# An encoder layer on eight cores: key weights loaded in halves, halo and memory sums in steps, and cross attention's blocks in another order

## The diff under test

- Start: both pieces of key weights are loaded in two halves of the columns each. TensorE goes over chunks 0 to 3 for both key heads chunk by chunk once the front halves are there; the sync engine issues the second x pair after the first front half.
- Halo: the reduction over 16 chunks on VectorE becomes three additions on GpSimd and four accumulating ones products on TensorE; the 16 products of halo, gain and root on VectorE become 16 scaled copies on ScalarE and one wide multiplication on VectorE.
- Memory: the halving sum of squares on GpSimd, before in one piece after the queries, becomes seven additions of 512 columns, six of them between the query heads, and the ones products take two parts.
- Windowed attention: of 16 units two, not three, start beside the queries (steps 0 and 2), the rest at steps 4 to 23.
- Output projection: the read of x for the residual is held from chunk 6 on until the weight piece of output block 5 has landed.
- Cross attention: the first two query products are done together in parts; four output blocks of the first half stand around the last unit's turn and value; the sum for the next root comes after output block 9, not 7; scaling of the second half's h3 comes ahead of the first silus on ScalarE; more of the second half's chunks are normalised by GpSimd.
- Second feed forward: the sums of squares are spread over steps 2 to 24, with the root at step 28 (before 2 to 18 and 22), and the scalings over 31 to 59 (before 25 to 57).

The diff, cut to its core:

```diff
--- before.py
+++ after.py
@@ -155,7 +155,7 @@
 
     at = {}
     for u in range(16):
-        t = u * (nslots - 5) // 15
+        t = 2 * u if u < 2 else 4 + (u - 2) * (nslots - 9) // 13
         for d, phase in ((0, "score"), (1, "weigh"), (3, "turn"), (4, "value")):
             at.setdefault(t + d, []).append((-d, u, phase))
     return {t: [(phase, u) for _, u, phase in sorted(lst)] for t, lst in at.items()}
@@ -179,8 +179,8 @@
 OUT_RING.home = "c"
 CO = [(hf, c) for hf in range(2) for c in range(16)]
 CO_RING = SquareRing([(hf, "dve" if c % 8 == 1 or hf and c > 11 else "pool") for hf, c in CO], 8, closed=(15,))
-POOL_NORM = (8, 11, 14)
-DVE_NORM = [c for c in range(16) if c not in POOL_NORM]
+POOL_NORM = ((8, 11, 14), (3, 6, 9, 12, 15))
+DVE_NORM = [[c for c in range(16) if c not in POOL_NORM[hf]] for hf in range(2)]
 PASSES = ((0, 0, 512), (1, 0, 256), (1, 256, 256))
 FINAL_POOL = ((1, 3, 5, 7, 9, 11, 13, 15), (1, 3, 5, 7, 9, 11, 13, 15), (1, 4, 7, 10, 12, 14))
 LAST_PAIRS = 7
@@ -199,9 +199,9 @@
     return plan
 
 
-SUMS_AT = [spread(3, 55), spread(2, 18)]
-ROOT_AT = (58, 22)
-SCALE_AT = spread(25, 57)
+SUMS_AT = [spread(3, 55), spread(2, 24)]
+ROOT_AT = (58, 28)
+SCALE_AT = spread(31, 59)
@@ -693,13 +693,16 @@
         for hf in range(2):
             sums.append(take("R", 0, hf))
             pin("R", 0, hf)
-        for g in range(2):
-            pe.wait_ge(*landed[g])
-            for k in range(4):
+        for k in range(4):
+            for g in range(2):
+                pe.wait_ge("w front", g)
                 keys_step(keys, wk, 0, k, (g,))
         square_pair(sums[0], 0, 0)
         for k in range(4, 16):
-            keys_step(keys, wk, 0, k)
+            for g in range(2):
+                if k >= 8:
+                    pe.wait_ge(*landed[g])
+                keys_step(keys, wk, 0, k, (g,))
             if k % 2:
                 square_pair(sums[0], 0, (k - 3) // 2)
@@ -750,15 +753,15 @@
             project(both("q", 0, h), columns_of("in", h), h_of, normal(0))
             spent()
             if h == 3:
-                token_sums(("RH",), [(m.accH, ("halo sum",))], 128)
+                token_sums(("RH",), [(m.sqH[:, 128 * i:128 * (i + 1)], ("halo sum", 2)) for i in range(4)], 128)
             if h == 4:
                 for g in range(2):
-                    project([("kh", g)], columns_of("in", 8 + g), lambda i, k: m.hH[:, k, :], lambda i, k: ("hh", k), N=128)
+                    project([("kh", g)], columns_of("in", 8 + g), lambda i, k: m.hH[:, k, :], lambda i, k: ("hh",), N=128)
                     spent()
                 attend(0, 0)
             if h == 6:
                 wv = [weights("v", q).rearrange("p (k c) -> p k c", c=256) for q in range(2)]
-                values(0, 4, wv, [lambda k: m.hH[:, k, :]], lambda j, k: ("hh", k))
+                values(0, 4, wv, [lambda k: m.hH[:, k, :]], lambda j, k: ("hh",))
                 spent(2)
             if h > 4:
@@ -874,6 +878,15 @@
             if hf == 1:
                 spent()
 
+        def first_queries():
+            out = [take("cq", it, u) for u in range(2)]
+            for u, ks in ((0, range(0, 13)), (1, range(0, 8)), (0, range(13, 16)), (1, range(8, 16))):
+                for k in ks:
+                    pe.wait_ge("h2", it, 0, k)
+                    mm = e.matmul(out[u], wq[u][:, k, :], m.hT[:, 0, k, :], start=k == 0, stop=k == 15, skip_group_check=True)
+                if k == 15:
+                    mm.then_inc(*made("cq", it, u))
+
         def scores(u):
@@ -903,21 +916,26 @@
                 mm = e.matmul(out, m.Vm[:, j, h * 128:(h + 1) * 128], m.PTc[:, u % 2, j, :], start=j == 0, stop=j == 1)
             mm.then_inc(*made("cv", it, u))
 
+        def output(hf, c):
+            out = take("co", it, hf, c)
+            for k in range(4):
+                pe.wait_ge("oc", it, 4 * hf + k)
+                mm = e.matmul(out, wc[c // 4][:, c % 4, k * 128:(k + 1) * 128], m.qcT[:, k, hf, :], start=k == 0, stop=k == 3)
+            mm.then_inc(*made("co", it, hf, c))
+
         def outputs(hf, q):
             for c in range(4 * q, 4 * q + 4):
-                out = take("co", it, hf, c)
-                for k in range(4):
-                    pe.wait_ge("oc", it, 4 * hf + k)
-                    mm = e.matmul(out, wc[q][:, c % 4, k * 128:(k + 1) * 128], m.qcT[:, k, hf, :], start=k == 0, stop=k == 3)
-                mm.then_inc(*made("co", it, hf, c))
-            if hf == 1:
@@ -927,13 +945,17 @@
             if t == 1:
                 for hf in range(2):
                     token_columns(("xr", it, hf), ring_parts("out", it, OUT_RING, hf), 4)
-            if t >= 8:
+            if t == 8:
+                output(0, 3)
+            elif t > 8:
                 outputs(0, t - 8)
         for q in range(4):
-            outputs(1, q)
-            if q == 1:
-                token_sums(("RX", it, 0), ring_parts("co", it, CO_RING, 0))
-                pin("RX", it, 0)
+            for c in range(4 * q, 4 * q + 4):
+                output(1, c)
+                if c == 9:
+                    token_sums(("RX", it, 0), ring_parts("co", it, CO_RING, 0))
+                    pin("RX", it, 0)
+            spent()
 
     def step(quad, name):
@@ -1238,14 +1260,10 @@
         for h in range(2, 8):
             for hf in range(2):
                 q_rope(0, h, hf)
-            if h == 2:
-                for i in range(4):
-                    dve.wait_ge("halo sq", i)
-                e.tensor_reduce(m.accH, m.sqH.rearrange("p (c t) -> p t c", t=128), AX.X, ALU.add).then_inc(*dve.tick("halo sum"))
             if h == 3:
                 dve.wait_ge("rstd", 0, "halo")
-                for c in range(16):
-                    e.scalar_tensor_tensor(m.hH[:, c, :], m.xhalo[:, c, :], m.gain(0, c), m.rstdH, ALU.mult, ALU.mult).then_inc(*dve.tick("hh", c))
+                dve.wait_ge("hh raw", 15)
+                e.tensor_tensor(m.hH, m.hH, m.rstdH.unsqueeze(1).to_broadcast([128, 16, 128]), ALU.mult).then_inc(*dve.tick("hh"))
             if h == 4:
                 attend(0, 0)
@@ -1520,17 +1538,26 @@
             dve.wait_ge("cmax", it, u, 1)
             e.tensor_tensor(m.st_ng[:, s4, :], m.st_mx[:, s4, :], m.rq[:, 1, 4 * hf:4 * hf + 4], ALU.mult).then_inc(*dve.tick("cneg", it, u))
 
+        def output(hf, c):
+            residual("x2", it, ("co", it, hf, c), hf, c)
+            add_squares("co", it, CO_RING, CO_RING.after[16 * hf + c], m.sq8)
+
         def outputs(hf, q):
             for c in range(4 * q, 4 * q + 4):
-                i = 16 * hf + c
-                residual("x2", it, ("co", it, hf, c), hf, c)
-                add_squares("co", it, CO_RING, CO_RING.after[i], m.sq8)
+                output(hf, c)
                 if hf == 1 and q == 3:
-                    normalise(it, 0, DVE_NORM[c - 12])
+                    normalise(it, 0, DVE_NORM[0][c - 12])
 
         for t in range(12):
             if t < 8:
                 queries(t)
+            if t == 8:
+                weigh(6)
+                for c in range(3):
+                    output(0, c)
+                scores(7)
+                output(0, 3)
+                continue
             if 0 <= t - 1 < 8:
                 scores(t - 1)
             if 0 <= t - 2 < 8:
@@ -1539,7 +1566,7 @@
                 outputs(0, t - 8)
         for q in range(4):
             outputs(1, q)
-        for k in DVE_NORM[4:]:
+        for k in DVE_NORM[0][4:]:
             normalise(it, 0, k)
@@ -1919,6 +1946,9 @@
             for c in range(4 * i, 4 * i + 4):
                 act.wait_ge("xh", c)
             e.activation(m.sqH[:, i * 512:(i + 1) * 512], m.xf[:, i * 512:(i + 1) * 512], AF.Square).then_inc(*act.tick("halo sq", i))
+        act.wait_ge("h", 0, 0, 9)
+        for c in range(16):
+            e.activation(m.hH[:, c, :], m.xhalo[:, c, :], AF.Copy, scale=m.gain(0, c)).then_inc(*act.tick("hh raw", c))
         rsqrt(("RH",), m.rstdH, product("RH")[:, 0:128], None, "rstd", 0, "halo")
         for h in range(3, 8):
@@ -2078,13 +2108,13 @@
                     *act.tick("ec", it, u, n, empties=("cs", it, u, n // 2) if n % 2 else None))
 
         def outputs(hf, q):
-            if hf == 1 and q == 2:
-                scale_of_h3(it, 0)
             for c in range(4 * q, 4 * q + 4):
+                if hf == 1 and c == 10:
+                    scale_of_h3(it, 0)
                 x = m.xT[:, hf, c, :]
                 act.wait_ge("x2", it, hf, c)
                 square("co", it, CO_RING, 16 * hf + c, x, m.sq8)
-                if c in POOL_NORM:
+                if c in POOL_NORM[hf]:
                     act.wait_ge("mm", "cq", it, 4 * hf + 3)
                     e.activation(m.hT[:, hf, c, :], x, AF.Copy, scale=m.gain(2, c)).then_inc(*act.tick("h3r", it, hf, c))
@@ -2317,15 +2347,29 @@
             for h in range(4):
```

(79 more changed lines are left out.)

## What the kernel has to compute

```python
def rms_norm(t, g):
    y = t * lax.rsqrt(jnp.mean(t * t, axis=-1, keepdims=True) + RMS_EPS)
    return y * g

# per batch element: x (2048 tokens, 2048 channels), mem (256, 2048)
h = rms_norm(x, g_mix)
q, k, v, cu, cb, cc, gl = split(h @ w_in)        # 1024, 256, 256, 3 x 1024, 4096 columns
# A: 8 query heads, 2 key heads, blocks of 128 with the block before and after, a sink logit
y_attn = windowed_gqa_sink(rope(q), rope(k), v, sink) @ w_attn_out
# C: gated centred convolution of width 3
y_conv = (cb * short_conv_centred(cc * cu, conv_w)) @ w_conv_out
g_a, g_c = split(sigmoid(gl + b_gate))
x = x + (g_a * y_attn + g_c * y_conv) @ w_o
# cross attention: 4 heads of 128 into 256 memory tokens
x = x + memory_cross_attention(rms_norm(x, g_cross), rms_norm(mem, g_mem), w_cq, w_ckv, w_co)
# feed forward, hidden width 5632
hf = rms_norm(x, g_ffn)
x = x + (silu(hf @ w_gate) * (hf @ w_up)) @ w_down
return rms_norm(x, g_final)
```

## Baseline

| | |
|---|---|
| time, median of 3 runs | 3279.41 us (3276.95 to 3296.85) |
| the profiled execution | 3277.33 us |
| its span, slowest core | 3276.3 us (cores 3267.6 to 3276.3) |
| TensorE busy | 3181.9 us (97%) |
| VectorE busy | 2092.6 us (64%) |
| ScalarE busy | 1061.7 us (32%) |
| GpSimd busy | 1245.4 us (38%) |
| mean busy share of the 16 DMA engines at the start, 0 to 60 us | 0.90 |
| chain that ended last | PE 84%, DVE 6%, issue 4%, DMA 3% |

### One profiled run, no edit

The page is one execution under the profiler, slowest core; times in us unless marked ns, Lnnn a source line. Parts: engine busy times, 40 slices in busy tenths (PEclk is TensorE's granted clock), DMA queues, the critical chain, the costliest instruction groups (busy, mean ns, idle before and its releaser), DMA issues.

```text
span 3276.3 us, 50927 instructions; the slowest of 8 cores (3267.6 to 3276.3 us)
## 1 busy us (share of the span) xinstructions
PE 3181.9 (97%) x15557; PEld 1482.6 (45%) x15557; DVE 2092.6 (64%) x3174; ACT 1061.7 (32%) x2009; POOL 1245.4 (38%) x1256
## 2 busy tenths in 40 slices
PE   7899999999999999999999999999989999999998
PEld 4455444444344444444454444444434444444445
DVE  6855655576765756566567656657676665757575
ACT  3343323236322222222313432223552322222225
POOL 4644222343432424243245422333453442434243
PEclk9999999999999999999999999999999999999999
DMA  8644565583455455555694445458435655666654
GB/s 194 108 78 78 84 91 89 86 187 55 71 97 104 92 108 97 103 98 96 126 251 70 70 69 88 84 91 186 71 64 108 134 112 95 125 135 126 134 105 128
DMA packets 118212, 351.14 MB, mean 107 GB/s; under 512 B 13120, under 2 KB 21696, under 8 KB 117952
## 3 DMA queue, kind: packets, MB, share of 16 engines
q0 software_dynamic: 70992, 258.01, 47.5%
q1 hardware_dynamic: 45808, 88.83, 8.7%
q10 hardware_dynamic: 1152, 1.05, 0.1%
HBM read 580.66 MB, written 25.17 MB: 185 GB/s over the span
## 4 chain that ended last, share of the span: by engine, by line
PE 84%; DVE 6%; issue 4%; DMA 3%; POOL 2%; ACT 2%; DVEq 0%; ACTq 0%; POOLq 0%; SPq 0%
PE ps L1001 62%; PE ps L579 14%; DMA arena<-wp 2%; DVE arena L1570 1%; POOL arena L2274 1%; DVE arena L1684 1%; PE ps L859 1%; PE ps L1101 1%; PE ps L1033 1%; PE ps L1084 1%; PE ps L641 1%; PE ps L648 1%; DVE arena L1563 1%; DMA arena<-xT 1%; PE ps L632 1%
## 5 line engine op out<-in xcount | busy, mean ns | idle before, releaser
L1001 PE MATMUL ps<-arena 128*128 128x512 bf16 x10416 | 2258.1, 379 | 24.6 <-ACT ps L2110 12.2
L1001 PEld LDWEIGHTS ps<-arena 128*128 128x128 bf16 x10416 | 1014.9, 98 | 1266.5 <-issue 54.7
L2262 POOL DMA_DIRECT2D arena<-wp x492 | 273.5, 556 | 1405.3 <-PE ps L1001 1045.9
L579 PE MATMUL ps<-arena 128*128 128x512 bf16 (+2 forms) x2528 | 558.1, 379 | 14.4 <-DVE arena L1149 7.9
L2110 ACT ACTIVATE ps<-ps 128x512 f32<-128x512 f32 x242 | 140.8, 582 | 903.8 <-PE ps L1001 804.9
L579 PEld LDWEIGHTS ps<-arena 128*128 128x128 bf16 x2528 | 246.7, 99 | 306.8 <-issue 29.3
L1622 DVE TENSOR_TENSOR ps<-ps,arena 128x512 f32<-128x512 f32 x162 | 112.8, 697 | 403.3 <-PE ps L1001 403.1
L2527 POOL TENSOR_TENSOR arena<-arena 128x512 f32<-128x512 f32 x160 | 212.5, 1348 | 177.6 <-ACT arena L2119 98.6
L1563 DVE TENSOR_TENSOR arena<-arena 128x1024 bf16<-128x1024 bf16 (+1 forms) x242 | 261.4, 1099 | 9.7 <-DMA arena<-wp 9.7
L1684 DVE TENSOR_TENSOR arena<-ps,arena 128x512 f32<-128x512 f32 x320 | 209.9, 682 | 68.4 <-PE ps L1001 61.9
L1570 DVE TENSOR_TENSOR arena<-arena 128x1024 bf16<-128x1024 bf16 (+1 forms) x242 | 192.5, 814 | 0.0
(11 more groups left out here) (192 smaller groups left out, 2602.0 us busy)
## 6 DMA issues: line engine op xcount, KB each, us to landing
arena<-wp POOLq DMA_DIRECT2D x492, 512.0 KB, 5.8
arena<-xT SPq DMA_DIRECT2D x48, 512.0 KB, 19.6
arena<-xT SPq DMA_DIRECT2D x64, 256.0 KB, 8.2
arena<-kept SPq DMA_DIRECT2D x64, 256.0 KB, 4.2
outT<-arena SPq DMA_DIRECT2D x48, 256.0 KB, 4.5
kept<-arena SPq DMA_DIRECT2D x32, 256.0 KB, 11.0
outT<-arena SPq DMA_DIRECT2D x24, 128.0 KB, 1.9
arena<-cs SPq DMA_DIRECT2D x4, 576.0 KB, 25.9
```

The source lines that it names most:

```text
L579: mm = e.matmul(out[i][:, 0:N], w[:, k0 + k, :], rhs(i, k), start=k == 0, stop=k == KC - 1)
L1001: mm = e.matmul(out, w[:, k, :], m.moving(quad, name, k), start=k == 0 and name in ("M1", "M5"), stop=k == n - 1, skip_group_check=True)
L2262: e.dma_start(out=m.wb[:, i % NBUF, 0:ne], in_=d.wp[PIDX[pieces[i]], :, 0:ne]).then_inc(*event)
```

## On the chip

Run time stayed within half a per cent, up by 0.41%.

| | before | changed |
|---|---|---|
| median | 3280.79 us (23 runs) | 3293.27 us (23 runs) |
| ratio to before, 95% interval | | 1.0041 (1.0025 to 1.0057) |
| span, slowest core of the profiled execution | 3276.3 us | 3291.6 us |
| TensorE busy, slowest core | 3181.9 us | 3189.8 us |

A forecast was written before the change was run, and what follows sets the result against it. TensorE was taken to bound the kernel, busy 3181.9 of 3276.3 us. The terms sum to 24 us gained, of which two thirds, 16 us, were counted on: predicted time 3263 us, range 3250 to 3277.

The forecast's parts named there:

- the term for the second iteration's attention: Second iteration's windowed attention: the one rope wait of 4.4 us mostly saved by the later attention units, 3 us gained.
- a late residual and weight issues behind the memory's squares: Output projection and GpSimd: 7 us lost each iteration, 14 in all, against gains of only 10, 3283 us; no chance given.
- The start: First value products: TensorE begins earlier on front halves of key weights, mostly lost again waiting for value weights; 1 us gained.
- Halo and queries: First iteration: halo reduction wait and most score and rope waits go, against 2 us more ones products; 8 us gained.
- Output weights: Output projection: holding x back saves 4 us of the 5.5 in two waits of 2.8 us for weight sums.
- Cross attention: Cross attention: three output blocks fill the pauses before the last value and turn; 3.5 us each iteration, 7 in all.
- The later roots: Second feed forward: the later roots give 1 us.

## Looking back

### Why the prediction was wrong

**The cause.** The change moved the windowed attention's units to other steps of the convolution, and seven of the 16, where it was one, are now scored in the step behind the convolution's gate projection. There VectorE first does two convolution taps of 1.28 us each and masks the scores only then; ScalarE's exponentials wait for the masks, its copy of the previous value stands behind the exponentials in its list, and TensorE's next projection needs the bank that this copy frees. In the second iteration this made waits of 8.5 us for the copy and of 4.7 us on VectorE, and with the lower clock after them the stage went from 288.8 to 301.8 us. With the old steps put back alone the changed kernel took 3275.7 us instead of 3293.3; with the new steps kept and the attention work put ahead of the two taps on VectorE it took 3275.45 us; that brought the second iteration's stage back whole, to 288.0 us, and 3.6 of the 7.1 us of the first's. The kernel before, given the new steps with three units beside the queries as it had, took 3316.6 us, 0.8% over before by the ratio; the changed kernel with two beside the queries, but the later units at the old steps, took 3278.9 us. So the place among the projections carries 14.4 of the 17.6 us. The other 3 us go with the number of units beside the queries, and only in the first iteration: there TensorE waits 7.2 us for the memory's sum once the third unit's work no longer stands ahead of it, and that work comes on top in the next stage.

**The step that failed** is the term for the second iteration's attention: the one rope wait of 4.4 us there was to be mostly saved by starting the attention units later, 3 us gained. That wait did vanish, but the stage became 13.0 us longer. The prediction priced the wait that the move takes away and not what the move does at every later step, and it had no term for the first iteration's convolution, where the traces show +8.4 us. A rival for it was not named either: the one named, a late residual and weight issues behind the memory's squares, gave 3283 us by other ways. With the masks ahead of the taps the new steps did save something in that stage, 288.0 us against 288.8 before.

**The start: 1 us forecast.** Most of what the key weights' front halves gain was to come back as a longer wait for the value weights. The waits before the value products on core 5 were 16.4, 2.4 and 0.2 us, 19.0 in all; now they are

```profile
PE ps L657 <- DMA arena<-wp: 10.8, 2, 9.2
PE ps L657 <- DVE arena L1185: 7.0, 3, 6.0
PE ps L678 <- DMA arena<-wp: 1.9, 1, 1.9
```

19.7 us. The front halves landed earlier, but what came back was not the wait for the value weights (2.4 and 1.9 us): 7.0 us are waited for the scaled x chunks that VectorE makes (L1185), and that line itself waited 24.4 us in all for x to land. The 1 us did not show: the last value products of the stage began at 64.9 us instead of 63.3 on core 5, and 0.6 us later in the mean of the eight cores.

**Halo and queries: 8 us forecast, near what came.** From those value products to the memory's sum it was 90.8 us and is 86.3 on core 5, 4.5 us less; in the mean of the eight cores it was 92.0 and is 85.2, 6.8 us less. The 2.9 us wait for the halo reduction went. At the end TensorE now waits 7.2 us for the memory's sum (6.3 on the slowest core), where before 3.3 us for a bank and 1.2 us for the sum stood. The seven smaller additions did not make this wait: with the attention units' old steps put back alone, the same additions left none, and the sum began at the same time, 148.2 us in the mean of the eight cores (changed 148.4, before 154.6); the kernel before, given only the new steps, waited 7.3 us there for its sum in one piece.

**Output weights: 4 us forecast.** Holding x back was to let the weights land in time. Right in kind: the wait of 2.8 us for weight sums is gone in both iterations on core 5. A wait of 2.1 and 1.6 us for cross attention's query weights came at the end of the same stretches. Holding x back was not run by itself, and the first iteration's stage from the output projection to the feed forward, 5.3 us shorter on core 5, is only 1.0 us shorter in the mean of six cores, so how much of the 4 us came stays open.

**Cross attention: 7 us forecast, no gain seen.** Three output blocks were to fill TensorE's pauses. From 765 to 885 us the waits listed add to 9.3 us before and to 9.1 us changed; in the second iteration, from 2340 to 2465 us, to 9.6 us and 9.6 us. The three output blocks do fill the old pauses, but on VectorE they put three additions (1.88 us) ahead of the last unit's maximum, and the value product then waits 3.6 us, in each iteration. With the attention units' old steps put back the kernel took 3275.7 us, with cross attention's old order put back as well 3272.5 us; this 3.2 us is no more than the intervals of the two leave open.

**The later roots: 1 us forecast.** The stretch from the second output projection to the end, which has them, is 1042.8 us before and 1043.1 after; no gain shows.

Without the attention's new steps the change gains about 4 us (3275.7 us, and 3279.9 for the kernel before measured beside it; 2 to 11 us by the interval of its ratio, 0.9966 to 0.9994). The other terms of the forecast are 21 us, 14 at the two thirds that it counted on, so they were too large as well: cross attention's 7 us above all.

**The clock.** Busy time of TensorE from 1688 us to the end of the second iteration's stage was 277.6 us before and is 281.8 us, for the same products; the granted clock is 0.99 and 0.98 over it. Some 3 us of the difference are slower products: two projections of 32 matmuls took 10.0 and 8.7 us instead of 7.07, where before one took 8.75 after the rope wait. The granted clock was 0.50 from 1851 to 1857 us and 1.00 from 1858 us on, the lower level (1.2 GHz) and the full one (2.4 GHz). The Trainium skill ("TensorE: Matmul & The Clock Gate", "Terms") gives 4/8 as the throttle's half rate and 8/8 as the full one. The trace agrees with 0.50 and 1.00.

### What to carry to other kernels

When units of pipelined work are moved to other steps, read for each engine's list what now stands ahead of each phase, at every step and not only where the wait is that the move is to cure: moving the masks ahead of two operations of 1.28 us won 17.8 us here. Look for a copy that frees a bank behind work that waits for another engine: TensorE, busy 97% of the time, then waits for the slowest of three. Here the masks were moved, not the copy; putting the copy ahead of the exponentials was not tried. Work that stands ahead of a wait TensorE has anyway costs little: moving one unit from there to the next stage cost some 3 us. Filling a pause on one engine also puts the filler's work into the lists of the engines that end the pause. And compare stages over all cores: one core alone showed a gain of 5.3 us where the mean of six was 1.0.

### What the runs showed of the hardware that was not expected

Pauses of 1.10 and 1.88 us, in a stretch where TensorE is otherwise always busy, were followed by a granted clock of 0.68 over 8 us and 0.85 over the next 6. The length of the pauses alone does not tell: in two later rounds of the same trace pauses of 0.50 and 1.88 us at the same place were followed by a projection of 7.07 us, at full clock, and one pause of 2.19 us was followed by a projection of 8.7 us in the changed kernel and of 7.07 us in the kernel with two units beside the queries and the later ones at their old steps. In the second iteration's attention stage about 4 us of the 13 are more busy time and not waits, some 3 of them such slower products.
